# Tile 0's expert sum on the four quarters of TensorE's array, two rows of V at a time

### What does this kernel compute?

```python
def peer(h, wq, subkeys, u_tab, v_tab):
    ...
    best_v, best_j = lax.top_k(cand_v, PEER_TOPK)
    ids = jnp.take_along_axis(cand_id, best_j, axis=-1)
    gates = jax.nn.softmax(best_v, axis=-1)
    ...
    def block(args):                      # 128 tokens, 128 experts each
        xb, ib, gb = args
        ub = jnp.take(u_tab, ib, axis=0)
        a = jnp.einsum('td,ted->te', xb, ub, preferred_element_type=jnp.float32)
        w = gb * jax.nn.gelu(a, approximate=False)
        vb = jnp.take(v_tab, ib, axis=0)
        return jnp.einsum('te,ted->td', w.astype(vb.dtype), vb)
```

### What does the change do?

For tile 0 two rows of V are taken together. Each 128x128 diagonal is split into its two 64x64 blocks, and each block is a product of its own on one quarter of the array. The blocks of the even row lie on the array's own diagonal and add into the old two banks; those of the odd row cross it, so that its tokens 0 to 63 are summed in partitions 64 to 127 and the other way round, in two more banks (2 and 3). Late router jobs rotate through banks 0 and 1. At the end of tile 0 ScalarE copies the two odd banks into `hrow`, and TensorE adds them, with halves exchanged, by identity products that also close the sums. The loop over tile 0's later groups is unrolled. Tile 1 is as before.

```diff
@@ plan_banks
+    b.next, b.width = 0, 2
+    for half in range(2):
+        b.plan(("peer odd", half), 2 + half)
     for jobs in late_router():
@@ ScalarE, after tile 0's last piece
+            for half in range(2):
+                pb = await_full(act, ("peer odd", half))
+                free(act.activation(hrow[:, 0, half * 512:(half + 1) * 512], pb[:, :], ACT.Copy), ("peer odd", half))
@@ TensorE
-            def peer_group(n, b, t, pair=None):
-                for s in range(GROUP):
-                    peer_row(n, b, t, s, pair)
+            def peer_pair(n, s):
+                b = n % 2
+                for odd in range(2):
+                    rows_landed(pe, v_landed, n, b, s + odd)
+                pe.wait_ge(diag_ready, n * GROUP + s + 2)
+                for half in range(2):
+                    a = slice(half * 512, (half + 1) * 512)
+                    for odd in range(2):
+                        pb = bank[banks.jobs[("peer odd", half) if odd else ("peer", 0, half)][0]]
+                        for i in range(2):
+                            o = 64 * (i ^ odd)
+                            rows = slice(64 * i, 64 * i + 64)
+                            last = pe.matmul(pb[o:o + 64, :], diag[b][rows, s + odd, rows], v_place(n, b, s + odd)[rows, a],
+                                             start=False, stop=False, skip_group_check=True)
+                        if half == 1:
+                            last.then_inc(v_free, 1)
+
+            def peer_group(n):
+                for s in range(0, GROUP, 2):
+                    peer_pair(n, s)
 
             def open_sums(t):
+                for job in [("peer odd", half) for half in range(2 if t == 0 else 0)]:
+                    pe.matmul(claim(pe, job)[:, :], zeros, hrow[:, t, 0:512], start=True, stop=False, skip_group_check=True)
                 for half in range(2):
                     pb = claim(pe, ("peer", t, half))
                     pe.matmul(pb[:, :], zeros, hrow[:, t, half * 512:(half + 1) * 512], start=True, stop=False,
...
             for n, jobs in enumerate(late_router()):
-                peer_group(n, n % 2, 0)
+                peer_group(n)
                 for job in jobs:
                     router_step(job)
-            for n in range(len(late_router()), DEEP):
-                peer_group(n, n % 2, 0)
-            with pe.Fori(DEEP // 2, NG // 4) as m:
-                for b in range(2):
-                    peer_group(m * 2 + b, b, 0, m)
+            for n in range(len(late_router()), NG // NT):
+                peer_group(n)
             for half in range(2):
+                pb = bank[banks.jobs[("peer odd", half)][0]]
+                full(pe.matmul(pb[:, 0:GROUP], zeros, pT[:, 1, 0:GROUP], start=False, stop=True, skip_group_check=True),
+                     ("peer odd", half))
+            for half in range(2):
+                drained(pe, ("peer odd", half))
                 pb = bank[banks.jobs[("peer", 0, half)][0]]
-                full(pe.matmul(pb[:, :], zeros, hrow[:, 0, half * 512:(half + 1) * 512], start=False, stop=True,
-                               skip_group_check=True), ("peer", 0, half))
+                for i in range(2):
+                    rows, o = slice(64 * i, 64 * i + 64), 64 * (1 - i)
+                    last = pe.matmul(pb[o:o + 64, :], ident[rows, rows], hrow[rows, 0, half * 512:(half + 1) * 512],
+                                     start=False, stop=True, skip_group_check=True)
+                full(last, ("peer", 0, half))
             open_sums(1)
```

### What does the profiler show before the change?

How to read it: one execution, slowest core, us unless ns; L and a number is a source line. 1 busy time by engine, 2 the same in 40 slices (tenths; PEclk the granted TensorE clock), 3 DMA queues, 4 the chain that set the end, 5 groups by cost and what they waited for, 6 DMA issues and landing times.

```text
span 1109.5 us, 11288 instructions
## 1 busy us (share of the span) xinstructions
PE 976.7 (88%) x3307; PEld 527.5 (48%) x3307; DVE 658.1 (59%) x1547; ACT 326.1 (29%) x816; POOL 523.6 (47%) x578
## 2 busy tenths in 40 slices
PE   3999999999998788777869989879798998699998
PEld 3858655864543233222325534334353443355654
DVE  5957776985764864765675675567445554332142
ACT  4113232222221211111053634412254440144161
POOL 1210011667777777777656645656564573100000
PEclk9999999999999789998889999999899999899999
DMA  9998855999999999999999999999999998894760
GB/s 340 322 386 324 312 196 175 376 380 404 409 409 411 412 413 411 412 414 410 398 412 409 411 406 406 402 410 398 411 410 406 408 390 329 315 342 136 276 228 19
DMA packets 142040, 394.90 MB, mean 356 GB/s; under 512 B 16744, under 2 KB 23456, under 8 KB 141856
## 3 DMA queue, kind: packets, MB, share of 16 engines
q0 software_dynamic: 75392, 274.86, 62.9%
q1 hardware_dynamic: 64224, 118.61, 29.5%
q10 hardware_dynamic: 2368, 0.76, 0.3%
HBM read 393.15 MB, written 1.05 MB: 355 GB/s over the span
## 4 chain that ended last, share of the span: by engine, by line
PE 52%; DMA 30%; POOL 6%; issue 5%; DVE 4%; ACT 2%; SPq 0%; DVEq 0%; POOLq 0%; ACTq 0%
DMA wring<-in_peer_u,ids 18%; PE bank L1777 17%; PE bank L1825 12%; PE bank L1508 8%; DMA wring<-in_peer_v,ids 4%; POOL wring L998 4%; DMA wring<-in_ada_w 3%; PE bank L1585 3%; PE bank L1846 2%; DMA R<-in_w_in 2%; DMA R<-in_peer_u,ids 2%; PE bank L1498 1%; DMA last_row<-in_peer_v,ids 1%; DVE wring L2389 1%; POOL R L998 1%
## 5 line engine op out<-in xcount | busy, mean ns | idle before, releaser
L2389 DVE CUSTOM_DVE_ANT_0 wring<-wring,bank 128x1024 f32<-128x1024 f32 x224 | 273.2, 1220 | 223.6 <-DMA wring<-in_peer_u,ids 220.5
L998 POOL DMA_INDIRECT wring<-in_peer_v,ids x224 | 211.8, 946 | 154.8 <-PE bank L1777 78.2
L1777 PE MATMUL bank<-wring,R 128*128 128x512 f32 x496 | 241.7, 632 | 42.6 <-ACT R L1266 34.7
L998 POOL DMA_INDIRECT wring<-in_peer_u,ids x224 | 215.3, 961 | 76.0 <-issue 57.9
L1777 PE MATMUL bank<-wring,modb 128*128 128x512 f32 x384 | 182.6, 615 | 26.1 <-DMA wring<-in_peer_v,ids 15.2
L1777 PEld LDWEIGHTS bank<-wring,R 128*128 128x128 f32 x496 | 95.8, 200 | 168.6 <-issue 142.6
L1777 PEld LDWEIGHTS bank<-wring,modb 128*128 128x128 f32 x384 | 70.9, 194 | 117.2 <-issue 85.3
L1051 POOL TENSOR_SCALAR small<-small 128x1 f32<-128x1 f32 (+3 forms) x13 | 2.5, 193 | 212.5 <-ACTq L1347 118.7
L1825 PE MATMUL bank<-R,hT 128*128 128x512 f32 (+1 forms) x192 | 90.4, 597 | 5.5 <-DMA R<-in_w_in 5.5
L1825 PE MATMUL bank<-wring,hT 128*128 128x512 f32 (+1 forms) x192 | 83.6, 587 | 0.0
L1259 ACT ACTIVATE small<-small 128x8 f32<-128x8 f32 x32 | 6.7, 209 | 230.9 <-DVE small L2389 230.9
(11 more groups left out here) (387 smaller groups left out, 1247.4 us busy)
## 6 DMA issues: line engine op xcount, KB each, us to landing
wring<-in_w_in SPq DMA_DIRECT2D x14, 2048.0 KB, 14.5
wring<-in_ada_w SPq DMA_DIRECT2D x8, 2048.0 KB, 14.1
R<-in_w_in SPq DMA_DIRECT2D x8, 2048.0 KB, 19.7
wring<-in_w_out SPq DMA_DIRECT2D x6, 2048.0 KB, 10.7
wring<-in_ada_w SPq DMA_DIRECT2D x8, 1024.0 KB, 15.3
R<-in_w_out SPq DMA_DIRECT2D x4, 2048.0 KB, 19.8
wring<-in_peer_wq SPq DMA_DIRECT2D x2, 2048.0 KB, 10.4
wring<-in_peer_u,ids POOLq DMA_INDIRECT x224, 13.2
```

The lines of the kernel that those rows point to most:

```text
L998: pool.indirect_dma_start(dst, None, table, bass.IndirectOffsetOnAxis(index, 0)).then_inc(landed, 16)
L1777: last = pe.matmul(pb[half][:, :], diag[b][:, s, :], v_place(n, b, s)[:, half * 512:(half + 1) * 512], start=False, stop=last_row, skip_gr ...
L2389: dve.tensor_tensor_reduce(row, row, h_psum(t), 1.0, 0.0, ALU.mult, ALU.add, a8[:, b, s:s + 1]).then_inc(u_free, 1)
```

### How fast was the old version?

| | |
|---|---|
| time, median of three runs | 1110.95 us |
| span of the profiled execution | 1109.5 us |
| TensorE matmul busy | 976.7 us (88%) |
| VectorE busy | 658.1 us (59%) |
| GpSimd busy | 523.6 us (47%) |
| ScalarE busy | 326.1 us (29%) |
| moved by DMA | 394.90 MB, mean 356 GB/s |
| expert products, L1777, tile 0 | about 229 to 591 us |
| chain that ended last | PE 52%, DMA 30%, POOL 6%, issue 5% |

### Faster or slower?

About level: a run takes 0.25% more time than it did.

| | before | after |
|---|---|---|
| median, 8 runs each | 1111.14 us (1110.36 to 1112.41) | 1114.64 us (1112.91 to 1117.12) |
| ratio to before | | 1.0025, interval 1.0013 to 1.0036 |
| span of the profiled execution | 1109.5 us | 1115.3 us |
| TensorE matmul busy | 976.7 us | 910.9 us |
| mean granted clock | 0.963 | 0.914 |

The kernel became slower by 3.5 us in the medians (0.32%; the ratio on record is 1.0025, and its interval, 1.4 to 4.0 us over the kernel before, holds both), although TensorE is busy 66 us less. The profiled execution after the change was the longest of its eight (1117.12 us), so its span is not compared with the one before; places inside the two traces are. In the kernel before, the sums of tile 0 are closed at 549.66 us (L1808); the products of L1777 behind that, up to 591 us and beyond, belong to tile 1.

A forecast was written before the change was run, and what follows sets the result against it. The prediction took gathered rows, with the DMA engines saturated, and not TensorE to bound tile 0's experts. It summed 1110.95 + 2.4 (late start) - 0.8 (refund) = 1112.6 us, between 1109.3 and 1115.5.

The forecast's parts named there:

- late start: At the opening of tile 0's sums: group 0 starts 2.4 us later, from two more zero products (+1.7) and a bank wait (about +0.8).
- The path: In tile 0's experts, the kernel waits for gathered rows, not TensorE; some 110 us of freed TensorE time booked as nothing.
- The overlap of the quarters: In tile 0's expert products, four quarter products run side by side, so an eight-row group falls from 13.90 to about 7 us.
- the refund: In tile 0, earlier groups that come out of TensorE sooner give some 0.8 us of the late start back.
- GpSimd's busy share: From 300 to 400 us in tile 0, GpSimd, which issues the gathers, is busy 75.61 of 100 us.
- The drain: At the end of tile 0, emptying the odd banks is hidden behind queued gathers; nothing added to the sum.

### Why was the prediction right, and which of its terms were off?

**Main cause.** The change made the kernel slower (1111.14 to 1114.64 us in the medians; ratio 1.0025, interval 1.0013 to 1.0036) because it starts the first expert group of tile 0 2.95 us later (231.54 against 228.59 us). GpSimd's gathers wait for the first buffer that this group frees, 5.56 us instead of 2.68, and the DMA engines run dry: 14 GB/s from 234 to 236 us instead of 328. Behind that hole they are busy throughout, before and after (share 1.03 from 250 to 570 us), so the end moves with it. With only that late start put into the kernel before, and all products at full width, it took 1114.45 us; with the late start taken out of the changed kernel it took 1112.11 us, beside 1111.66 us for the kernel before on the same chip.

**The path was right.** The prediction said that tile 0's experts wait for gathered rows and that freed TensorE time is worth nothing there. In the trace after, TensorE is busy 195.22 us of the stretch from 250 to 570 us instead of 266.31, and the DMA engines' share is 1.03 in both. With the late start gone and the quarters kept the ratio to before was 1.0004 (0.9993 to 1.0015): no net gain shows.

**The overlap of the quarters was right.** That four products on the four quarters of the array run side by side was read from small 64x64 products of another part of the kernel, and a group of eight rows was forecast at about 7 us; the first one took 7.10 instead of 13.90. The Trainium skill, page TensorEngine Tiling (Array Packing), Tiling Modes, says that the array splits into four independent 64x64 tiles; by this trace it does, even on float32 with 512 columns. The same page, Restrictions and Gotchas, says that different row tiles cannot access the same PSUM bank simultaneously. Here the two blocks of an even row use different rows of the array and the same bank, in different partitions, and the group still took 7.10 us for 64 records, 0.11 us each, where a full record takes 0.43; a quarter of that is 0.11. The measurement decides: for this layout no such serialisation shows.

**The late start was mis-sized a little.** The prediction gave 1.7 us to the two extra zero products and 0.8 to the wait for the copy out of the last router job's bank, and called that 2.4; its own terms make 2.5. It came to 2.95: the opening began 1.06 us later (227.94 against 226.88), of which 0.78 is the wait on that copy and 0.13 is that the copy itself started later in this execution, and the two openings took 1.79 and 1.81 us from start to start where the one before took 1.71. The wait of GpSimd grew by 2.88 us. With the even sums opened first, which need no bank just used, the copy ran beside them; the wait of GpSimd was then 4.54 us and the time 1113.2 us.

**The step that failed is the refund.** The prediction took 0.8 us off again because the quarters would let earlier expert groups come out of TensorE sooner, and it named no row for it. They do come out sooner: from 240 to 300 us TensorE is busy 41.9 of 60 us, where it was busy throughout before. But nothing in that stretch waits for them. In the kernel before, no gather from 232 to 531 us has more than 0.31 us of idle time ahead of it, and the DMA engines' share is 1.03 at 410 GB/s. So the changed kernel sends the 28th gather of tile 0's experts 3.0 us late and the 265th, 300 us further on, 2.9 us late, and its transfers, 3.4 us behind at 250 us (summed from the GB/s), are 2.9 us behind at 260 and 3.0 at 600. The half microsecond between the first two is not the quarters' work, as it came back with full-width products and the late start alone too (3.6, then 3.0).

**GpSimd's busy share looked like room and was none.** The prediction quotes it as 75.61 of 100 us. One gather takes 0.94 us and 0.30 us pass to the next, which the share leaves out: 1.24 us in all, and from 300 to 400 us the kernel before has 81 of them, 100.4 us by that pace. At 128 rows of 4 KB each that asks for 423 GB/s, hardly more than the 410 that were moved, and the time from a gather's issue to its landing grows from 6.3 us (240 to 260 us) to 13.7 (500 to 530 us, rows of U). It is therefore the DMA engines that cannot catch up there. Once that much stands queued, a pause of GpSimd costs them nothing: in the kernel before it waits 4.36 us up to 586.65 us, and they still move 410 GB/s from 580 to 590 us (a row of its timeline and one of its windows):

```profile
586.65 1.01 POOL L998 DMA_INDIRECT wring<-in_peer_v,ids  x1 [4.36 <-PE bank L1777]
580.00:590.00 10.00, 7.51 (x15) 3.36 (x16) 6.41 (x14) 4.35 (x12) 4.61 (x5) 0.83 1.03 410
```

At 231 us, with 5 to 7 us from issue to landing, its wait went through to them.

**The size.** Without the refund and with the start as measured the sum would have been 1110.95 + 2.9 = 1113.9 us; 1112.6 us was forecast and 1114.64 measured. The 0.7 us between is not clear of noise: the interval of the measured loss is 1.4 to 4.0 us, and the runs of the changed kernel scatter by 4.2 us. The forecast loss of 1.6 us lies in that interval as well, so it is the traces that show the refund to be wrong, and not the time. The outcome held likeliest, within 0.2% (0.46), is not what the median shows; slower by over 0.2% had 0.41. With the quarters but without the late start the kernel lay 0.45 us over the kernel before, with an interval that includes none; whether the lower clock costs a few tenths in some executions stays open.

**The drain was rightly left out of the sum.** Copying the two odd banks, which hold the odd rows' sums, and adding them back takes TensorE from 552.54 to 555.68 us. The DMA share in that stretch is 1.04 before and 1.03 after, and the changed kernel's transfers, 3.0 us behind the kernel before's at 530 us, are 3.0 us behind at 600.

### What carries over to other kernels?

Before making an engine faster, ask what it does while others start up: a product that runs once, ahead of the first step that frees a buffer, can cost more than hundreds of faster products earn in a stretch that is bound elsewhere. Read an issuing engine's slack from the pace of its instructions, the time from one start to the next, and not from its busy share. Then ask what stands queued behind it: in this kernel a wait of GpSimd was lost for good where it let the DMA engines run dry ahead of a stretch that kept them busy throughout, and a wait of 4.36 us later, with 12 us from issue to landing, cost them nothing. Sums can be opened by the first real product instead of a zero product, and an opening that needs a bank just used is best put behind one that does not.

### What was not expected of the hardware?

The granted clock fell with TensorE's load: 0.92 with 266.31 us busy from 250 to 570 us, 0.78 with 195.22 us (and 0.95 with 266.45 us in the kernel with full products and the late start). Of its two levels, 2.4 and 1.2 GHz, the lower one was thus granted for 44% of the stretch instead of 16%. The windows:

```profile
250.00:570.00 320.00, 266.31 (x618) 117.51 (x617) 206.59 (x499) 59.15 (x163) 237.24 (x249) 0.92 1.03 409
```

of the kernel before, and

```profile
250.00:570.00 320.00, 195.22 (x1077) 66.07 (x1074) 207.75 (x505) 58.03 (x160) 237.18 (x251) 0.78 1.03 410
```

of the kernel after. The Trainium skill, TensorE: Matmul & The Clock Gate, What's actually happening, says that the low clock is the default state and that activity releases the throttle; the two rows agree. TensorE's busy time in the stretch fell by 27%, and that of tile 0's expert products from 250 us on from 231.93 to 161.29 us, 30% and not half. Part of that is the clock. Two runs of 16 quarter records, from the trace of the kernel after:

```profile
306.55 1.95 PE L1805 MATMUL bank<-wring,modb 64*64 64x512 f32 x16 [1.35 <-ACT modb L1269]
310.82 3.53 PE L1805 MATMUL bank<-wring,modb 64*64 64x512 f32 x16 [2.33 <-issue]
```

The granted clock is 1.00 from 306.60 to 308.40 us and 0.50 from 310.90 to 314.00. With the late start taken out and the clock nearly as low (0.80), the time was the kernel before's to within 0.15%, so what the low clock costs here shows little or nothing in the end.
